# A hybrid recurrent decoder step on one Trainium2 core: the recurrent stage put in another order

**Profile.** One profiled execution on the slowest core, in us unless ns is written; L12 is line 12 of the kernel. 1 busy time (PEld: TensorE's weight loads), 2 busy tenths in 40 slices (PEclk: granted clock), 3 DMA queues, 4 the chain that ended last, 5 costly groups with the idle time before them and its releaser, 6 DMA issues.

```text
span 1978.5 us, 24274 instructions
## 1 busy us (share of the span) xinstructions
PE 1664.4 (84%) x9499; PEld 1235.6 (62%) x9499; DVE 1016.7 (51%) x1034; ACT 746.4 (38%) x667; POOL 232.9 (12%) x170
## 2 busy tenths in 40 slices
PE   3799738556467999997889679999999999999994
PEld 2577527335345777676657557777777777777773
DVE  4400051565542000004531368788888888888887
ACT  1112030102100111003011267777777777776764
POOL 0000030331029920000000010000000000000020
PEclk6699965678788999998789789999999999999998
DMA  4633592432061333342455279999999999999993
GB/s 161 180 114 126 193 320 76 156 128 86 25 230 64 127 127 114 117 130 68 150 170 197 112 275 334 368 334 379 334 366 334 371 340 377 336 361 336 382 325 133
DMA packets 241283, 437.96 MB, mean 221 GB/s; under 512 B 18869, under 2 KB 163014, under 8 KB 240968
## 3 DMA queue, kind: packets, MB, share of 16 engines
q1 hardware_dynamic: 224278, 404.64, 57.9%
q10 hardware_dynamic: 14226, 20.22, 3.0%
q0 software_dynamic: 2720, 12.26, 1.9%
HBM read 411.07 MB, written 26.02 MB: 221 GB/s over the span
## 4 chain that ended last, share of the span: by engine, by line
PE 41%; issue 41%; DVE 10%; DMA 4%; ACT 2%; POOL 1%; ACTq 1%; SPq 0%; POOLq 0%; DVEq 0%
PE PS L713 10%; PE PS L561 5%; PE PS L738 5%; DVE arena L1313 4%; PE PS L862 4%; DMA ring<-in_ada_w 3%; PE PS L585 2%; PE PS L504 2%; PE PS L697 2%; DVE xh L1313 2%; PE PS L622 1%; PE PS L670 1%; PE PS L539 1%; DVE xh L1337 1%; PE PS L516 1%
## 5 line engine op out<-in xcount | busy, mean ns | idle before, releaser
L946 PE MATMUL PS<-exact 128*112 128x512 f32 (+1 forms) x3360 | 759.5, 384 | 28.0 <-DVE exact L1313 28.0
L946 PEld LDWEIGHTS PS<-exact 128*112 128x112 f32 x3360 | 563.3, 176 | 206.4 <-DVE exact L1313 39.5
L1313 DVE TENSOR_TENSOR exact<-arena,exact 128x2048 fp32r<-128x2048 f32 (+1 forms) x160 | 346.6, 2182 | 75.5 <-ACT exact L1239 74.5
L1239 ACT ACTIVATE exact<-arena 128x2048 fp32r<-128x2048 f32 (+1 forms) x160 | 292.5, 1833 | 131.5 <-PE PS L946 131.4
L1313 DVE TENSOR_TENSOR exact<-ring,exact 128x2048 fp32r<-128x2048 f32 (+3 forms) x128 | 255.8, 2009 | 67.0 <-ACT exact L1239 66.7
L1239 ACT ACTIVATE exact<-ring 128x2048 fp32r<-128x2048 f32 (+2 forms) x128 | 216.6, 1706 | 58.6 <-PE PS L946 58.5
L713 PE MATMUL PS<-xh,ring 128*128 128x320 f32 x704 | 192.6, 437 | 26.7 <-DVE xh L1337 26.7
L713 PEld LDWEIGHTS PS<-xh,ring 128*128 128x128 f32 x704 | 135.3, 192 | 84.0 <-DVE xh L1337 27.2
L1313 DVE TENSOR_TENSOR arena<-arena 128x512 f32<-128x512 f32 (+10 forms) x151 | 96.7, 676 | 65.8 <-ACT arena L1113 48.3
L1851 POOL TENSOR_TENSOR exact<-ring,exact 128x256 fp32r<-128x256 f32 x8 | 20.6, 2581 | 726.5 <-ACT exact L1239 726.5
L561 PE MATMUL PS<-xh,ring 128*128 128x320 f32 x384 | 105.9, 440 | 0.0
(11 more groups left out here) (226 smaller groups left out, 1399.6 us busy)
## 6 DMA issues: line engine op xcount, KB each, us to landing
arena<-in_moe_w_in SPq DMA_DIRECT2D x80, 1024.0 KB, 7.2
ring<-in_ada_w SPq DMA_DIRECT2D x48, 1024.0 KB, 6.5
ring<-in_moe_w_in SPq DMA_DIRECT2D x48, 1024.0 KB, 7.0
arena<-in_moe_w_out SPq DMA_DIRECT2D x48, 1024.0 KB, 7.2
ring<-in_moe_w_out SPq DMA_DIRECT2D x32, 1024.0 KB, 7.5
arena<-in_moe_w_in SPq DMA_DIRECT2D x32, 768.0 KB, 6.1
ring<-in_moe_w_in SPq DMA_DIRECT2D x32, 768.0 KB, 4.7
ring<-in_ffn_w_in SPq DMA_DIRECT2D x22, 1024.0 KB, 5.9
```

The costliest lines, as they stand in the source:

```text
L946: last = pe.matmul(out, a[x], w[y], start=first and m == 0, stop=end and m == 2)
L1239: A(wparts[0][:, j % HRING, 0:n], eslab(j)[:, 0:n], ACT.Copy).then_inc(sem("rounded"), 1)
L1313: return V.tensor_tensor(out, a, b, op)
```

**Old kernel.**

| what | us |
|---|---|
| median of 3 runs | 1983.21 (1981.67 to 1985.33) |
| profiled execution, its own time | 1980.32 |
| span of that execution, first to last instruction | 1978.5 |
| PE busy | 1664.4 (84%) |
| DVE busy | 1016.7 (51%) |
| ACT busy | 746.4 (38%) |
| POOL busy | 232.9 (12%) |

**Computes.**

```python
q, f, i, g = split(h @ w_in)                 # each (tokens, 1024), 8 heads of 128
q = silu(q)
logf = log_sigmoid(f)                        # lower bound 0 in the only layer
k = 1 - exp(logf)
b = cumsum(logf)                             # per sequence
o = (q * exp(b)) @ state                     # what the state gives
  + (causal sum over s of (q_t . k_s * exp(b_t - b_s)) v_s)
new_state = exp(b_last) * state + (k * exp(b_last - b)).T @ v
o = rmsnorm(o, gnorm, per head) * silu(g)
x = x + gate * (o @ w_out)
```

**Patch.** The order of the work in layer 0's mixer, and some of its operations:

1. DVE's S5 set-up goes behind the first norm; ACT's part of it runs between the evictions of section f. PE transposes the S5 tables and states between the first and the second section.
2. The sections come as f, q, v. The gate section g is taken out of the projection: two of its tiles run in each of the units 15 to 18 (levels of tile 1). ACT copies these tiles and takes Silu of all at once at the end.
3. Exp, Ln, scan, exp(b) and the key decays run as soon as f (and q) are there, in buffers of their own (`kend`), under the rest of the projection.
4. The load of the states is issued in the middle of v, when prep has been stored. The zero fill of y_rows is issued behind the second norm's root.
5. `add_level` writes every level after a tile's first with a predicated copy in place of a multiply and an add.
6. The sample tile's output uses the states as the moving operand: 32 columns of q (8 of them a sequence's own) as weights, four sequences in four column groups, in two rounds; ACT copies them to `froms`, and a 0/1 matrix in `const` brings them into place.
7. `vmask` has two buffers, so POOL need not wait for the head just before.
8. The head norm goes by pairs of heads; gate and gnorm are multiplied in before the reciprocal, and w_out's first tile starts on the pairs that are ready.

```diff
-            for sec in (0, 3, 1, 2):
+            for sec in (1, 0, 2):
...
+            for what, n in mixed.items():
+                if what[0] == "g":
+                    put(n, hw[:, :, 3 * D + what[1] * 256:3 * D + what[1] * 256 + 256])
+                else:
+                    part, at = divmod(what[1] * 512 + what[2] * 256, 6 * D)
+                    put(n, ada[:, part * KT:part * KT + KT, at:at + 256])
...
+            section(0)
+            pe.wait_ge(sem("ssm_rows"), 1)
...
+            section(1)
...
+                if u in g_at:
+                    m = mixed["g", g_at[u]]
+                    arrived(m)
+                    for half in range(2):
+                        if half == 0:
+                            take_bank4("hin_credit", 4 + g + 1)
+                        else:
+                            pe.wait_ge(sem("mod_rows_read"), pairs1[-1] + 1)
+                            pe.wait_ge(sem("hin_credit"), 4 + g - 1)
+                        for k in range(KT):
+                            last = pe.matmul(PS[:, 4 + half, 0:T], ring[:, m % RING, k * 256 + half * P:k * 256 + half * P + P],
+                                             hT[:, k, :], start=(k == 0), stop=(k == KT - 1))
...
-                                         vmask[0:64, half * 4:half * 4 + 4, :], start=True, stop=True)
+                                         vmasks[h % 2][0:64, half * 4:half * 4 + 4, :], start=True, stop=True)
...
+                    for r in range(2):
+                        if r:
+                            pe.wait_ge(sem("froms_read"), 1)
+                        for h in range(H):
+                            for j in range(4):
+                                b = 4 * r + j
+                                last = pe.matmul(PS[32 * j:32 * j + 32, 6 + h // 4, (h % 4) * P:(h % 4 + 1) * P],
+                                                 ar(W8 * 3 + h * T + NP + b * NS, 32), st0[:, b, h, :], start=True, stop=True,
+                                                 skip_group_check=True)
+                        last.then_inc(sem("froms_psum"), 1)
...
-                            for b in range(NB):
-                                last = pe.matmul(o[:, b * NS:(b + 1) * NS], st0[:, b, h, :],
-                                                 hf[:, h, NP + b * NS:NP + (b + 1) * NS],
-                                                 start=False, stop=(b == NB - 1), skip_group_check=True)
+                            for r in range(2):
+                                last = pe.matmul(o, froms[:, r, h, :], const[:, C_SEL + r * n:C_SEL + r * n + n],
+                                                 start=False, stop=(r == 1), skip_group_check=True)
...
-                tt(out, src, mask, ALU.mult).then_inc(sem("level_read"), 1)
-                dve.wait_ge(sem("level_read"), masked.index(u) + 1)
-                if not first:
-                    return tt(scores[0:n, :, 0:n], scores[0:n, :, 0:n], out, ALU.add)
+                if not first:
+                    return V.copy_predicated(out, mask.bitcast(U32), src).then_inc(sem("level_read"), 1)
...
-            dve.wait_ge(sem("o_root"), 1)
-            step(V.reciprocal(hk, hk))
-            step(tt(hT[:], hT[:], hk, ALU.mult))
-            V.scalar_tensor_tensor(hT[:], hT[:], vecs[:, 48:49], hg, ALU.mult, ALU.mult).then_inc(sem("o_ready"), 1)
+            for p in range(H // 2):
+                dve.wait_ge(sem("o_squares"), p + 1)
+                V.scalar_tensor_tensor(pair(hT, p), pair(ho, p), vecs[:, 48:49], pair(hg, p), ALU.mult, ALU.mult)
+            for p in range(H // 2):
+                dve.wait_ge(sem("o_root"), p + 1)
+                step(V.reciprocal(pair(hf, p), pair(hf, p)))
+                tt(pair(hT, p), pair(hT, p), pair(hf, p), ALU.mult).then_inc(sem("o_ready"), 1)
...
-                    if h:
-                        pool.wait_ge(sem("state0_psum"), h)
+                    if h >= 2:
+                        pool.wait_ge(sem("state0_psum"), h - 1)
```

More of the change, by code:

```diff
@@ L203, in trunk @@
         decp = ar(o0 + 21504, H)
+        kend = hg
+        ho = hk
+        froms = ar(W8, 2, H, P)
+        vmasks = [vmask, st1.rearrange("p h e -> p (h e)").rearrange("p (b e) -> p b e", b=NB)]
         decs = ar(o0 + 21512, H, NB)
@@ L547, in _, with section @@
             normed()
-            pe.wait_ge(sem("ld_bc"), 96)
-            for a in range(2):
-                for m in range(2):
-                    last = tr(PS[:, 6, (a * 2 + m) * P:(a * 2 + m + 1) * P], x0n[a][:, m, :], P)
-            last.then_inc(sem("x0_psum"), 1)
-            with pe.Fori(0, 3) as s:
+            def section(s):
                 for h in range(H):
@@ L629, in _ @@
                 last.then_inc(sem("keys_used"), 1)
+                if u in g_at:
+                    m = mixed["g", g_at[u]]
+                    arrived(m)
+                    for half in range(2):
+                        if half == 0:
[6 more added lines that the diff above has]
+                                             hT[:, k, :], start=(k == 0), stop=(k == KT - 1))
+                            if half == 0 and k == 0:
+                                last.then_inc(slab_credit, 1)
+                        last.then_inc(sem("hin_psum"), 1)
+                        g += 1
                 if u in mod_at:
@@ L1083, in _ @@
                 g += 1
+            act.wait_ge(sem("hin_credit"), 4 + g)
+            step(A(hb, hb, ACT.Exp, scale=-1.0))
+            A(hb, hb, ACT.Ln, bias=1.0).then_inc(sem("softplus_ready"), 1)
+            for h in range(H):
+                act.wait_ge(sem("hin_psum"), g + 1)
+                A(hq[:, h, :], PS[:, g % 4, 0:T], ACT.Silu).then_inc(sem("hin_credit"), 1)
+                g += 1
+            act.wait_ge(sem("b_ready"), 1)
+            A(hf, hb, ACT.Exp).then_inc(sem("expb_ready"), 1)
+            A(decp, hb[:, :, NP - 1], ACT.Exp).then_inc(sem("expb_ready"), 1)
+            A(decs, hb[:, :, NP + NS - 1::NS], ACT.Exp).then_inc(sem("expb_ready"), 1)
+            act.wait_ge(sem("kend_args"), 1)
+            A(kend, kend, ACT.Exp).then_inc(sem("decays_ready"), 1)
             for j in range(4):
@@ L1121, in _ @@
                     decay(ekq[decayed.index(u) % 4][:, :, 0:n])
+                if u - 1 in g_at:
+                    for half in range(2):
+                        h = 2 * g_at[u - 1] + half
+                        act.wait_ge(sem("hin_psum"), g + h + 1)
+                        A(hg[:, h, :], PS[:, 4 + half, 0:T], ACT.Copy).then_inc(sem("hin_credit"), 1)
                 if u - 1 in mod_at:
@@ L1125, in _ @@
                     continue
+                if i == 2:
+                    for r in range(2):
+                        act.wait_ge(sem("froms_psum"), r + 1)
+                        A(froms[:, r].rearrange("p (c h) e -> p c (h e)", c=2), PS[:, 6:8, :], ACT.Copy)\
+                            .then_inc(sem("froms_read"), 1)
+                if i == 1:
+                    act.wait_ge(sem("hin_credit"), 4 + g + H)
+                    A(hg, hg, ACT.Silu).then_inc(sem("g_ready"), 1)
                 for part in range(H * n // 512):
@@ L1529, in _ @@
                 if u - 1 in masked and u != unit_end.get(units[u - 1][0]):
[L1530 to L1532 removed]
+                    add_level(u - 1)
+                    dve.wait_ge(sem("level_read"), masked.index(u - 1) + 1)
                 if u in sample_at:
```

223 lines of the change are left out of this document (118 added, 105 removed).

**Estimate beforehand.** Bound: the chain of stages before about 605 us, priced by wall time on TensorE. Terms 23.7 + 76 + 1.5 + 14.1 + 0.8 - 28.3 + 9.1 + 2 = 98.9 off 1984 give 1884 us, range 1866 to 1912.

**After the run.** The kernel now needs 5.1% less time.

The changed kernel takes 1880.98 us (median of 4 runs, 1877.94 to 1886.37) against 1983.49 for the kernel before on the same chip (1981.67 to 1985.33): a ratio of 0.9486, 95% interval 0.946 to 0.9512. Forecast was 1884 (1866 to 1912). The profiled execution took 1877.94 us, its span is 1876.1, the mean granted clock 0.916.

What follows compares the result with a forecast made beforehand.

Steps and rivals of the forecast that it cites:

- 1, set-up: Start of kernel to the projection: copies of vecs and x come first, ada_w starts 22.7 us earlier; gain 23.7 us.
- 2, gate section and hole: Projection to first unit: gate section out 34.5 us, TensorE's hole closed 40.35, first unit 1.1 sooner; gain 76.
- 3, sample stage: Sample units gain 1.5 us; sample output 19 instead of 33.14, rounds 8 and heads' products 8.4, gain 14.1.
- rival B: Sample output: froms products do not run side by side, 42 us instead of 19, total 1907; chance 0.08.
- 4, tile 0: Tile 0: one unit loses its POOL collision, another's key products wait +6.6 us, end -5.0; net gain 0.8.
- D's half about two passes: Moved set-up work is late, or copies predicated take two passes: 10 to 20 us, total 1899; chance 0.19.
- Rival F: Tile 0: DVE's key products wait for two POOL arguments, 2.3 instead of 6.6 us, total 1880; chance 0.08.
- 5, gate tiles: Tile 1's last levels: two gate tiles in each of units 15 to 18, 50.0 us instead of 21.69; cost 28.3.
- 6, head norm: Last o eviction to end of output projection: 59.9 us instead of 69.0, last pair at +25.7; gain 9.1.
- 7, second norm: Second norm: POOL comes some 2 us later, saving DVE 2 us; the last eight operations stay at 16.41.
- Rival C: Zero fill delays the prep load past the second norm: eight operations 2.67 not 16.41 us, total 1869; chance 0.10.
- The signs of being wrong: Wrong if a wait precedes table transposes or froms products, a slab is awaited at gate tiles, the expert stage changes length.

Runs made afterwards that it cites:

- Experiment 1: Changed kernel with VectorE's S5 set-up and ScalarE's part of it back in front of the copies of vecs and x: 1908.11 us, ratio 0.9626.
- Experiment 9: Changed kernel with the softplus, exponentials and key decays put back behind v, the moved loads kept: 1913.59 us, ratio 0.9635.
- experiment 3: Changed kernel with the zero fill of y_rows issued right behind v instead of behind the second norm's root: 1899.3 us, ratio 0.9588.
- Experiment 2: Changed kernel with all eight gate tiles in one block behind unit 15 instead of two in each of four units: 1889.57 us, ratio 0.9518.
- experiment 4: Changed kernel with the sample output made as before, states as the stationary operand and no froms: 1895.48 us, ratio 0.9555.
- experiment 7: Changed kernel with POOL beginning its S5 tables only when the second norm is done: 1872.88 us, ratio 0.9439.
- experiment 5: Changed kernel with one vmask buffer, POOL waiting for the head just before: 1863.05 us, ratio 0.9409.
- Experiment 10: Changed kernel with both POOL waits (behind key products, behind second norm), and st1's update moved behind the head norm's reciprocals: 1853.11 us, ratio 0.9331.
- experiment 6: Changed kernel with POOL making masks and arguments only behind DVE's key products, both mask buffers kept: 1854.5 us, ratio 0.9347.
- experiment 8: Changed kernel with both POOL waits: arguments behind the key products, S5 tables behind the second norm: 1850.82 us, ratio 0.9319.

**Why the prediction was right.**

**1, set-up.** Right in kind, 26.2 for 23.7. ada_w starts 21.4 us earlier (forecast 22.7; x's transposes begin 1.4 us later than before, at 12.00 against 10.56). More than that came from the stretch behind: ada_w ended sooner after its start, and the norm's sums took 6.19 us. The table transposes stand between f and q with no wait ahead of them. Experiment 1 returns it: the projection starts 25.3 us later.

**2, gate section and hole.** Right to 0.2 us. Experiment 9 shows the chain's share, 28.4 for the 26.3 forecast. The share of the DMA issue was right in size and wrong in its nature: I carried 12.89 us of issue to a place behind the norm, and there it took 0.63 (0.64 in experiment 3). Nothing in the sum hung on it, but I argued a cover for a cost that wasn't there.

**3, sample stage.** Right: 19.39 for 19, by two errors that cancel. The rounds take 5.3 us for 8: at the high clock 1.96, 0.1 us under the bound from L504 (2.1), and rival B, a full slot for each product, falls. The 24 products behind them take 11.7 us for 8.4. The clock falls among them (0.78 to 212.00, then 0.50), but that is not all: a head's three products take 0.95 us at first and 1.66 later, 0.32 and 0.55 a product, where my bounds were 0.25 and 0.44. That the stage came out at 19 is luck.

**4, tile 0.** The event came where it was put: the six key products sum to 24.9 us instead of 20.9, 4.0 more for the 4.2 forecast, and the end shrank from 14.6 to 9.4 us (forecast 9.5). CopyPredicated takes 1.27 us for 128x1024, one pass, so D's half about two passes falls. The sum was off by 2.3 us, by a thing I had not in it, worth 3.4: in one unit early in tile 0 adaLN and the state product run at the low clock (249.40 to 258.60, clock 0.50; L686 3.78 us instead of 1.98). It is there once in each of the seven profiles of kernels with two mask buffers and an unhindered POOL (the changed one, experiments 1 to 4, 7 and 9) and in none of the other five. That it goes with this edit is so far shown by counts; how, stays open: the rows ahead of the unit are alike in both.

Rival F fell. A DVE product waited past several of POOL's arguments of 1.03 to 1.11 us: 7.82 us for two beside six, 7.48 for a single instruction beside eight in experiment 5. In every batch of six or eight it got in once, ahead of the last argument, and only that one is lengthened (1.54 or 2.12 us). The Trainium skill (SBUF — State Buffer, "SBUF: two separate sides") gives the pair of ports to whichever instruction starts first, for that instruction; with an argument in progress it would let DVE in after about one. These batches don't agree; the batches of two can't tell, since after one argument is there also ahead of the last. The rows of the second norm do agree: there each of DVE's slowed operations ends 0.15 us after one of POOL's, one for one. What makes the two places differ stays open.

**5, gate tiles.** Right in kind, 1.7 us too dear: two tiles and their level take 10.4 us, 8.6 and 1.8, where I had 8.6 and 2.0 and one more us for a slow start. Experiment 2 shows that interleaving itself saves 7.2 us; I had it in the sum as "hides under the tiles" without a price.

**6, head norm.** Right: 59.9, last pair at +26.3 (25.7), reciprocals 4.14. No run undoes this item by itself. Experiment 10 shows that DVE sets the start of the output projection, and that 2 us won there need not reach the end.

**7, second norm.** 4.3 for 2. The eight operations cost the 16.41 us forecast. The two before them took 0.69 each instead of 2.28, 3.2 us, since POOL came 1.7 us later, counted from the sums' start (forecast 2); the other 1.1 are the sums, 6.27 us instead of 7.40, at a clock of 0.73 instead of 0.61. Rival C, which would have saved 17 us, did not come in the change; experiments 5 and 6 got half of it by being 1.5 and 1.3 us ahead, experiment 7 the 13.7 us of the eight operations. I judged it by the transfer's length. Being first is not what decides either: in experiment 3 DVE began its eight 0.08 us ahead of POOL and all eight were slow, timeline there:

```profile
504.98 16.55 DVE L1406 TENSOR_SCALAR xh<-xh,scale_a,modst 128x256 f32<-128x256 f32 x8
505.06 7.66 POOL L1924 TENSOR_TENSOR arena<-arena,modst 128x1024 f32<-128x1024 f32 x4 [129.47 <-DMA arena<-s_prep]
```

What decides is how many of the eight are done when POOL starts: each of them takes 0.41 us without POOL and 2.0 to 2.5 beside it.

**The signs of being wrong.** No wait stands before the table transposes, and no slab is awaited at the gate tiles. A wait of 0.93 us does stand before the first round of froms products, for the last masked pass; at the same point the kernel before waited 1.56. From the SwiGLU's start to the end it is 1371.3 us instead of 1373.7.

**What stayed unclaimed.** The forecast costed tile 0 and the norm as they are, 1.5 us of loss and 4.3 of gain. That two waits on POOL free another 14 us in each (17.6 and 15.4 measured, less the 3.4 and 1.7 that went with the clock) was in the rows of before: 3.72 against 1.88, 16.41 against 2.67.

**What to carry to other kernels.**

Price a move by the wall time between the rows on the engine that sets the end, stage by stage: here each of nine stages came out within 3 us, though one of them moved by 76. Where a helper engine's work slows the one on the critical path, as POOL's did DVE's here (1.29 us became 7.82), order it by what the critical engine is doing and not by when its buffers come free: the second buffer made tile 0 longer, by 2.2 us of waits, and a wait of POOL for DVE's key products made it some 14 us shorter. Where the issue of a DMA is long, look first at what is in flight on its queue: here the same fill took 12.89 us to issue in one place and 0.64 in another.

**What the hardware showed that I had not expected.**

- Two DVE products of 128x512 with both operands in the arena take 1.29 us with POOL idle, 1.88 beside its mask operation, 3.72 beside the mask and two arguments. One product of 128x1024, 1.23 us by itself, stood 7.48 us and one 8.89 beside batches of eight, and went in ahead of the eighth.
- Products of 32 weight columns in four column groups with 128 moving float32 columns: 64 records in 1.96 us at a clock of 1.00, 31 ns a record, against 223 ns a record (28.6 us for 128) for 128 weight columns and 8 moving ones at a clock of 0.50.
- A fill of 10752 KB more than doubles the landing time of 1 MB loads on another queue: 15.6 us for 6.8 in the median.
- The same 16 records of a norm's sums took 7.42, 6.27 and 4.57 us, at a granted clock of 0.61, 0.73 and 1.00, in experiment 10, the changed kernel and experiment 8, whose projection just ahead of them is the same. What grants the one or the other clock there was not found.
